# Own-row squares on ScalarE and 512-column products with the values in an eight-core attention and pooling block

**Profiler page.** How to read it: one execution, slowest core, us unless ns; L and a number is a source line. 1 busy time by engine, 2 the same in 40 slices (tenths; PEclk the granted TensorE clock), 3 DMA queues, 4 the chain that set the end, 5 groups by cost and what they waited for, 6 DMA issues and landing times.

```text
span 335.4 us, 5050 instructions; the slowest of 8 cores (332.4 to 335.4 us)
## 1 busy us (share of the span) xinstructions
PE 322.5 (96%) x1926; PEld 286.4 (85%) x1926; DVE 238.8 (71%) x333; ACT 187.1 (56%) x339; POOL 61.1 (18%) x62
## 2 busy tenths in 40 slices
PE   7999979999999999999999999999999999999990
PEld 5888858888889899999999989888888888888990
DVE  1777999658999797784796859987965476465411
ACT  4678974662763867454727475854653564445312
POOL 4000793400000020311284302000000030110300
PEclk9999999999999999999999999999999999999997
DMA  7999887063658665453343534758677657754044
GB/s 195 285 332 347 275 235 240 0 193 122 160 198 240 213 192 193 139 176 126 127 146 129 169 125 133 215 154 280 212 202 232 212 180 252 236 189 140 2 125 125
DMA packets 20056, 62.42 MB, mean 186 GB/s; under 512 B 2752, under 2 KB 3520, under 8 KB 19904
## 3 DMA queue, kind: packets, MB, share of 16 engines
q1 hardware_dynamic: 19888, 62.10, 59.5%
q10 hardware_dynamic: 144, 0.01, 0.0%
HBM read 60.00 MB, written 2.10 MB: 185 GB/s over the span
## 4 chain that ended last, share of the span: by engine, by line
PE 86%; DVE 5%; issue 3%; DMA 2%; ACT 1%; SPq 0%; ACTq 0%; POOLq 0%; POOL 0%; DVEq 0%
PE ps L1188 18%; PE ps L1087 15%; PE ps L1089 15%; PE ps L1088 15%; PE ps L1189 9%; DVE wl L791 2%; DMA raw<-in_weights 2%; DVE act L796 1%; PE ps L1150 1%; PE ps L1151 1%; PE ps L1292 1%; PE ps L1303 1%; PE ps L1305 1%; PE ps L1176 1%; PE ps L1291 1%
## 5 line engine op out<-in xcount | busy, mean ns | idle before, releaser
L791 DVE TENSOR_TENSOR wl<-raw,wh 128x1024 fp32r<-128x1024 f32 x71 | 93.9, 1330 | 37.1 <-ACT wh L535 36.9
L535 ACT ACTIVATE wh<-raw 128x1024 fp32r<-128x1024 f32 (+1 forms) x77 | 78.2, 1025 | 49.4 <-DMA raw<-in_weights 28.9
L1188 PE MATMUL ps<-act,wh 128*128 128x512 f32 x256 | 90.7, 397 | 0.0
L1189 PE MATMUL ps<-act,wl 128*128 128x256 f32 x256 | 72.0, 281 | 0.0
L1188 PEld LDWEIGHTS ps<-act,wh 128*128 128x128 f32 x256 | 48.1, 188 | 10.7 <-issue 0.2
L1189 PEld LDWEIGHTS ps<-act,wl 128*128 128x128 f32 x256 | 48.3, 189 | 0.0
L1087 PE MATMUL ps<-act,wl 128*128 128x258 f32 (+3 forms) x128 | 36.8, 288 | 0.0
L1089 PE MATMUL ps<-act,wh 128*128 128x258 f32 (+3 forms) x128 | 36.5, 285 | 0.0
L1088 PE MATMUL ps<-act,wh 128*128 128x258 f32 (+3 forms) x128 | 36.3, 284 | 0.0
L791 DVE TENSOR_TENSOR xw_l<-raw,xw_h 128x1024 fp32r<-128x1024 f32 x16 | 19.6, 1225 | 14.6 <-ACT xw_h L535 14.3
L535 ACT ACTIVATE xw_h<-raw 128x1024 fp32r<-128x1024 f32 x16 | 17.0, 1061 | 17.4 <-DMA raw<-in_weights 17.4
(11 more groups left out here) (183 smaller groups left out, 637.7 us busy)
## 6 DMA issues: line engine op xcount, KB each, us to landing
raw<-in_weights SPq DMA_DIRECT2D x87, 512.0 KB, 4.4
h<-in_weights SPq DMA_DIRECT2D x11, 512.0 KB, 12.3
h<-in_x_own SPq DMA_DIRECT2D x4, 512.0 KB, 5.8
out<-h SPq DMA_DIRECT2D x8, 256.0 KB, 3.9
raw<-in_weights SPq DMA_DIRECT2D x6, 256.0 KB, 5.8
xt<-in_x_t SPq DMA_DIRECT2D x6, 256.0 KB, 14.8
halo_t<-in_x_halo_t SPq DMA_DIRECT2D x4, 256.0 KB, 14.1
fg<-in_fgain SPq DMA_DIRECT2D x1, 1024.0 KB, 8.3
```

The lines of the kernel that those rows point to most:

```text
L535: return nc.scalar.activation(dst, src, ACT.Copy, scale=scale)
L791: tt(split_slot(n, wl, xw_l), raw_buf(n), split_slot(n, wh, xw_h).bitcast(F32), ALU.subtract).then_inc(w_low, 1)
L1188: mm(ps[:, bank, :], w_h, act[:, k, :, NEAR:COLS], start=k == 0, stop=False)
L1189: return mm(ps[:, bank, 0:TOK], w_l, act_h[:, k, NEAR:COLS], start=False, stop=k == KT - 1)
```

**Starting point.**

| what | us |
|---|---|
| median of 3 runs | 337.73 (337.7 to 339.99) |
| the profiled execution's own time | 337.21 |
| its span on the slowest core (core 0) | 335.4 |
| spans of the eight cores | 332.4 to 335.4 |
| PE busy | 322.5 (96%) |
| DVE busy | 238.8 (71%) |
| ACT busy | 187.1 (56%) |
| POOL busy | 61.1 (18%) |

**Task.**

```python
hn = rms_norm(h, norm_gain)                  # x * rsqrt(mean(x*x) + EPS) * gain
proj = hn @ w_in
q, k, v, g_attn, u_pool, g_pool = jnp.split(proj, splits, axis=-1)
# attention: each chunk of 64 tokens sees its own and the chunk before (a band of 128 keys),
# the 16 meta tokens, and a sink logit per head
p = softmax(concatenate([s_meta, s_band, sink_col], -1))
out_r = einsum('bckgqm,bmkd->bcqkgd', p_meta, vm) + einsum('bckgqs,bcskd->bcqkgd', p_band, v_band)
mix = concatenate([a * silu(g_attn), p * silu(g_pool)], -1)
h = h + mix @ w_out
out = rms_norm(h, final_norm_gain)[:, N_META:]
```

**Patch.**

1. *Own rows.* The squares of xt in place, POOL's seven own sums and PE's own-row sums go. x_own (tokens on partitions) is loaded into the space of xt, 1 MB for each of the two tiles of 128 tokens, on SP behind the loads of units 18 and 19 and when the low parts of x are done. At n = 16 ACT squares each block (128x2048) with a sum along the row, and DVE makes the mean squares in two instructions. The keys' moves and queries' high and low parts stand one unit later, table and value tiles in other banks of PSUM.
2. *Probabilities.* POOL's divide writes the meta columns of all eight pairs to p_meta first, then the band of each group. `probs` transposes the four band blocks and, in one transpose, the 64 columns of p_meta for four pairs. ACT and DVE write its high and low part to pr (64 rows each), and ACT makes the block diagonal pm of 128x512 from it with four copies scaled by a mask column (`meta_blocks`, one unit behind).
3. *Products.* v_hl holds the values' high and low part side by side. `attend` is three 512-column matmuls: p_h with both parts, p_l with the high part, pm with the meta values. The upper 64 rows of the result are the low part's share.
4. *Attended.* For each group ACT copies that share to pv_low, DVE adds it in two halves to att, and multiplies with the gate: three DVE instructions a group for one a window, and at ATTEND_AT + 1.

```diff
-SQUARES_AT = [6 + i for i in range(KT // 2)]
+OWN_AT = (KV_UNITS * 4 + 2, KV_UNITS * 4 + 3)
+SQUARES_AT = AT_Q1 + 2
-RSTD_AT = AT_Q1 + 2
+HALO_SUM_AT = AT_Q1 + 2
-PV_AT = [max(ATTEND_AT[c, KVH - 1], GATE_END[A_TILES - 1] + 2) + 1 for c in range(WINDOWS)]
+ATTENDED_AT = [ATTEND_AT[c, KVH - 1] + 1 for c in range(WINDOWS)]
...
 # SP
             for n in range(AT_Q1, UNITS):
                 load(n)
+                if n in OWN_AT:
+                    sp.wait_ge(x_lo, KT)
+                    t = OWN_AT.index(n)
+                    sp.dma_start(x_rows[:, t, :], x_own[t]).then_inc(own_in, 16)
...
 # POOL, divide(c)
+                scaled(p_meta[:, c % 2, :, :], slice(0, PAIRS), slice(BAND, KEYS))
                 for v in range(KVH):
                     js = slice(PPK * v, PPK * (v + 1))
-                    nc.gpsimd.tensor_tensor(
-                        prob(c)[:, js, :], prob(c)[:, js, :],
-                        stat[:, c % 2, 5, js].unsqueeze(2).broadcast_to([P, PPK, KEYS]), ALU.mult).then_inc(p_norm, 1)
+                    scaled(prob(c)[:, js, 0:BAND], js, slice(0, BAND))
...
 # ACT
+            def own_squares(t):
+                act.wait_ge(own_in, 16 * (t + 1))
+                here = x_rows[:, t, :]
+                nc.scalar.activation(here, here, ACT.Square, accum_out=own_sq[:, t:t + 1]).then_inc(own_done, 1)
...
+            def meta_blocks(c, v):
+                n = c * KVH + v
+                act.wait_ge(pr_lo, n + 1)
+                act.wait_ge(pr_hi, n + 1)
+                act.wait_ge(blk_ready, 2)
+                for j in range(PPK):
+                    last = copy(pm[:, ts(j, P)], pr[:].bitcast(F32), blk[:, j:j + 1])
+                last.then_inc(pm_ready, 1)
+            def attended_low(c, v):
+                n = c * KVH + v
+                act.wait_ge(pv_done, n + 1)
+                if n > 0:
+                    act.wait_ge(pv_added, 2 * n)
+                copy(pv_low[:], ps[DH:P, 7, :]).then_inc(pv_low_moved, 1)
...
 # DVE
-            def attended(c):
-                dve.wait_ge(pv_done, KVH * (c + 1))
-                m = mixed[:, 0:PAIRS, ts(c, CHUNK)]
-                stt(m, heads(ps[:, 7, :], PAIRS), 0.5, m, ALU.mult, ALU.mult).then_inc(pv_evac, 1)
+            def attended(c, v):
+                n = c * KVH + v
+                dve.wait_ge(pv_low_moved, n + 1)
+                by_half = ps[0:DH, 7, :].rearrange("p (j a c) -> p a j c", a=2, c=CHUNK)
+                low = pv_low[:].rearrange("p (j a c) -> p a j c", a=2, c=CHUNK)
+                for a in range(2):
+                    tt(att[ts(a, DH), :, :], by_half[:, a], low[:, a], ALU.add).then_inc(pv_added, 1)
+                dve.wait_ge(pv_added, 2 * (n + 1))
                 dve.wait_ge(g_silu, A_TILES)
+                m = mixed[:, PPK * v:PPK * (v + 1), ts(c, CHUNK)]
+                stt(m, att[:], 0.5, m, ALU.mult, ALU.mult).then_inc(pv_evac, 1)
...
 # PE, probs(c, v) and attend(c, v)
-                for j in range(PPK):
-                    last = tp(ps[0:META, 6, ts(j, P)], prob(c)[:, PPK * v + j, BAND:KEYS], ident[:])
-                last.then_inc(p_tp, 1)
+                tp(ps[0:DH, 6, 0:P], p_meta[:, c % 2, PPK * v:PPK * (v + 1), :].rearrange("p j m -> p (j m)"), ident[:]).then_inc(p_tp, 1)
...
-                for a in range(2):
...
-                    parts(o, v_h[:, c, cols], v_l[:, c, cols], half(p_h), half(p_l), a == 0, False)
-                    last = mm(o, vm[:, cols], half(pm, 96), start=False, stop=a == 1)
+                mm(o, v_hl[:, c, v, :, :].rearrange("p s d -> p (s d)"), p_h[:], start=True, stop=False)
+                mm(ps[0:DH, 7, :], v_hl[:, c, v, 0, :], p_l[:], start=False, stop=False)
+                pe.wait_ge(pm_ready, n + 1)
+                mm(o, vm_hl[:, v, :, :].rearrange("p s d -> p (s d)"), pm[:], start=False, stop=True).then_inc(pv_done, 1)
```

More of the change, by code:

```diff
@@ L184 @@
 ATTEND_AT = {(c, v): SCORES_AT[c] + 8 + 3 * v for c in range(WINDOWS) for v in range(KVH)}
-PV_AT = [max(ATTEND_AT[c, KVH - 1], GATE_END[A_TILES - 1] + 2) + 1 for c in range(WINDOWS)]
-MIX_AT = [max(PV_AT[2 * t + 1], SCORES_AT[-1] + 8) + 1 for t in range(TILES)]
+ATTENDED_AT = [ATTEND_AT[c, KVH - 1] + 1 for c in range(WINDOWS)]
+MIX_AT = [max(ATTENDED_AT[2 * t + 1], SCORES_AT[-1] + 8) + 1 for t in range(TILES)]
 POOLED_AT = [U_END[j] + 3 for j in range(U_TILES)]
 POOLED_HIGH_AT = [POOLED_AT[j] if j < 4 else max(POOLED_AT[j], PW_AT[0] + 1) for j in range(U_TILES)]
-SUM_ORDER = (("own", 1), ("halo", 1), ("own", 2), ("own", 3), ("own", 4), ("halo", 2), ("own", 5), ("own", 6),
-             ("own", 7), ("halo", 3))
-X_SUMS = len(SUM_ORDER)
+X_SUMS = HALO_STEPS - 1
 H_AT = [UNITS // 4 + 4 * i for i in range(2 * TILES)]
@@ L285, in build @@
         p_l = sb("p_l", [P, PPK * P], F32R)
-        pm = sb("pm", [96, PPK * P], F32R)
+        p_meta = sb("p_meta", [P, 2, PAIRS, META])
+        v_rep = sb("v_rep", [P, P // META, META])
+        pr = sb("pr", [P, P], F32R)
+        pm = sb("pm", [P, PPK * P], F32R)
+        blk = sb("blk", [P, PPK])
+        pv_low = sb("pv_low", [DH, PPK * P])
+        att = sb("att", [P, PPK, CHUNK])
         rope_k = sb("rope_k", [P, 2, 1 + TILES, KVH * DH])
@@ L369, in pool_tile_sums, with repeated @@
             return sum(i // 2 + 1 for i in range(j + 1))
[L371 to L377, removed]
+        def repeated(ps_rows):
+            return ps_rows.rearrange("p (v d) -> p v d", v=KVH)
         def key_parts(kwin):
@@ L444, in _ @@
             nc.gpsimd.memset(ones[:], 1.0).then_inc(zeroed, 1)
[L446 to L461, removed]
+            nc.gpsimd.memset(vm_hl[:, :, 1, :].bitcast(F32), 0.0).then_inc(zeroed, 1)
+            for i in range(1, HALO_STEPS):
+                if i > 1:
+                    pool.wait_ge(x_sums, i - 1)
+                pool.wait_ge(halo_sq, i + 1)
+                first = halo_t[:, 0:HALO_STEP, :] if i == 1 else halo_sum[:]
+                nc.gpsimd.tensor_tensor(halo_sum[:], first, halo_t[:, ts(i, HALO_STEP), :], ALU.add).then_inc(x_sums, 1)
             pool.wait_ge(zeroed, 1)
-            pool.wait_ge(x_ms, 1)
+            pool.wait_ge(x_ms, 2)
             nc.gpsimd.tensor_tensor(nrm[:, 1, :], nrm[:, 0, :], half_c[:], ALU.pow).then_inc(rstd_ready, 1)
             pool.wait_ge(rstd_ready, 1)
-            nc.gpsimd.tensor_copy(rstd_b, nrm[:, 1, :].unsqueeze(2).broadcast_to([P, 1 + TILES, P])
+            nc.gpsimd.tensor_copy(wide[:], nrm[:, 1, :].unsqueeze(2).broadcast_to([P, 1 + TILES, P])
                                   ).then_inc(rstd_wide, 1)
@@ L714, in _ @@
                     halo_squares(HALO_SQUARES_AT.index(n))
-                if n in SQUARES_AT:
-                    squares(SQUARES_AT.index(n))
+                if n == SQUARES_AT:
+                    for t in range(TILES):
+                        own_squares(t)
                 if n == AT["q", 0, Q_UNITS - 1] + 1:
@@ L944, in sums, with own_block @@
                 nc.vector.reciprocal(st[:, 5, :], st[:, 2, :]).then_inc(r_ready, 1)
+            def own_block():
+                dve.wait_ge(const_in, 16 * N_CONST)
+                for r in range(2):
+                    rows = ts(r, DH)
+                    nc.vector.tensor_reduce(blk[rows, :], ident[rows, rows].rearrange("p (j m) -> p j m", j=PPK), AX_X,
+                                            ALU.add).then_inc(blk_ready, 1)
             def probs_low(c, v):
                 n = c * KVH + v
-                dve.wait_ge(pm_hi, 2 * n + 1)
-                tt(pm[32:32 + META, :], ps[0:META, 6, :], pm[0:META, :].bitcast(F32), ALU.subtract)
+                dve.wait_ge(pr_hi, n + 1)
+                if n > 0:
+                    dve.wait_ge(pm_ready, n)
+                tt(pr[DH:P, :], ps[0:DH, 6, 0:P], pr[0:DH, :].bitcast(F32), ALU.subtract).then_inc(pr_lo, 1)
                 dve.wait_ge(pt_hi, n + 1)
@@ L1043, in _ @@
                 for c in range(WINDOWS):
-                    if n == PV_AT[c]:
-                        attended(c)
+                    for v in range(KVH):
+                        if n == ATTEND_AT[c, v] + 1:
+                            attended(c, v)
+                if n == SCORES_AT[0] + 1:
+                    own_block()
                 for t in range(TILES):
@@ L1194, in feature_unit @@
                 pe.wait_ge(w_low, n + 1)
-                if i == 0 and m == 1:
-                    pe.wait_ge(v_lo, 2)
                 if i == 0 and m < 2:
@@ L1217, in sums_of_squares @@
                 for s in range(HALO_STEP):
-                    mm(ps[:, 6, 0:2], halo_sum[:, s, :], ones[:, 0:2], start=s == 0, stop=s == HALO_STEP - 1)
-                for t in range(TILES):
-                    for s in range(2):
-                        last = mm(ps[:, 6, ts(1 + t, 2)], sq_sum[:, s, ts(t, P)], ones[:, 0:2], start=s == 0, stop=s == 1)
+                    last = mm(ps[:, 6, 0:2], halo_sum[:, s, :], ones[:, 0:2], start=s == 0, stop=s == HALO_STEP - 1)
                 last.then_inc(x_sums, 1)
```

113 lines of the change are left out of this document (58 added, 55 removed).

**Forecast.** PE, busy 96% of the span, was taken as the bound. Core 6's 334.8 - 5.3 of PE work + 2.8 of waits = 332.3 us of span; with 1.8 around it and 0.5 to the median, 334.6 us, range 331.2 to 337.6.

**Outcome.** The edit saved 0.6% of the run time.

Over 20 runs of each kernel the median went from 338.24 to 336.24 us; the ratio is 0.994, with a 95% interval of 0.9925 to 0.9956, so 1.5 to 2.5 us were won where 3.1 had been forecast (334.6). The profiled execution took 335.39 us for a span of 333.5.

A forecast was written before the change was run, and what follows sets the result against it.

The forecast's parts named there:

- 2.8 lost: New PE waits in attention: 0.3 before window 3, 1.1 for the divide, 1.4 for pm of (3,0).
- the stall: PE's 2.1 us wait on core 0, fourth key/value unit; removal worth 0.6; rival that it stays: 335.2 us, chance 0.05.
- the last piece: Last 512 output columns, from unit 94; no step of the prediction had a wait for late weight splits there.
- PE's work, 5.3 us less: PE executes less: own-row sums 0.89, products with the values 2.0, meta transposes 2.4 us.
- The wait for the divide, 1.1 us: Group (3,0): attended part of (2,0) ahead of the maxima delays POOL's divide; PE waits 1.0 to 1.1 us.
- The wait for pm of (3,0), 1.4 us: Window 3: pooled moves end at 213.9, four copies at 215.3; PE's third attend matmul, due at 213.9, waits 1.4 us.
- Elsewhere 0.3: Six groups before window 3: block-diagonal copies mostly hidden by three units' distance; 0.3 us in all, ends 0 and 1.0.
- the signs of being wrong: PE waits at rstd transposes or in windows 0 to 2, late gate-stretch low splits, or L1021 over 1 us beside the divide.
- L796 near 0.9 throughout: Sign of being right: DVE's paired L796, slowed to 2.96 us beside POOL's own-row sums, stays near 0.9.
- Own rows in time: Second x_own megabyte lands at 57.6, slack 1.2 us at rstd transposes, cost nothing; late-landing rival 340.0 us, chance 0.07.
- L1021 held beside POOL: Rival: new attended product at (2,1) held by POOL's divide, 0.84 us more, 335.4 us; chance 0.06. The sum counted nothing.
- From 48 us on the time is what PE has to execute: Between 48 us and the end, PE cuts count in full until a splitting or attention step becomes late.

The follow-up runs named there:

- own rows alone: Kernel before with only the own rows' part (second x_own load, two long ACT squares, no own sums on POOL and PE), attention as before; ratio 0.9939.
- four buffers: Changed kernel with four raw buffers for weights instead of three, and eight early ones instead of seven; ratio 0.9866 to the kernel before.
- the best version: Changed kernel with two moved steps (DVE's attended part, ACT's block-diagonal copies) and four raw weight buffers; ratio 0.9795 to the kernel before, 330.81 us.
- the block diagonal first: Changed kernel with four raw weight buffers and ACT's four block-diagonal copies moved ahead of the same step's pooled moves; ratio 0.9837 to the kernel before.
- two moves in the order: Changed kernel with DVE's attended part of (2,0) behind window 3's maxima and ACT's block-diagonal copies ahead of the pooled moves; ratio 0.9854 with three raw buffers.

**Why the prediction was right, and where it missed.**

The direction, the size within its range and the two waits at (3,0) came as told. The forecast was 1.1 us more than was won, and by its steps this is what happened. From unit 14 to 94 it had 5.3 won and 2.8 lost, 2.5 net, and 2.9 came; the stall was put at 0.6, and own rows alone won 1.2 beside PE's work; the last piece was put at nothing, and four buffers priced it at 2.5. These add up to 1.6 won, within the measured 1.5 to 2.5. That the forecast lay no further off is in part luck: two terms too careful stood against the one that was missing.

- *PE's work, 5.3 us less.* Own rows 0.89 (19.38 to 18.49 in stage 14 to 20), as read from the earlier trace rows. All of it shows where nothing waits, in the best version: 14 to 94 took 246.4 against 252.0, 5.6 us. The 0.3 over the forecast are the transposes, worth 0.33 a group by starts (0.30 taken).
- *The wait for the divide, 1.1 us.* It was 1.2 in the view of waits, on all eight cores. That the attended part ahead of the maxima makes it was shown by moving it. POOL's first piece took 0.47 (0.4 taken), the two halves 1.22 and 1.28 (1.1).
- *The wait for pm of (3,0), 1.4 us.* Same mechanism, mis-sized: 0.7 in the view, on all cores. The view counts from the end of the row before, and matmuls overlap; by starts the third product came 1.07 us behind the second, where 0.23 is the pace, and the next matmul 0.1 late, so 0.95 was lost. The four copies cost 1.28 (1.4 taken), and the pooled moves began earlier than the sum had: at 208.35 on core 2, 1.9 us ahead of where PE, had it gone on, would have started the third product (210.27), and not 1.5:

```profile
207.40 1.05 ACT L535 ACTIVATE wh<-raw 128x1024 fp32r<-128x1024 f32 x1
208.35 1.55 ACT L535 ACTIVATE mixed<-ps,pscale 128x256 f32<-128x256 f32 x4
209.78 1.28 ACT L535 ACTIVATE pm<-pr,blk 128x128 fp32r<-128x128 f32 x4
```

- *Elsewhere 0.3.* Right in size. All eight cores lost 0.34 us for pm at (1,1), where the view of waits lists nothing: the third product started 0.45 behind the second, not 0.23, while the row of the second still ran. With the block diagonal first this is gone, the 0.35 us in 36 to 53. On core 2:

```profile
162.62 0.39 PE L1363 MATMUL ps<-p_l,v_hl 128*64 128x512 f32 x1
163.07 0.50 PE L1365 MATMUL ps<-pm,vm_hl 128*128 128x512 f32 x1
```

  Two cores lost 0.9 and 0.5 more at (0,1). Waits in windows 0 to 2 were among the signs of being wrong; they came, and small.
- *The stall of the fourth key/value unit, 0.6 us.* Mis-sized. I read it as core 0's and took the next core's span for what comes after. It wanders, so its removal is worth more on the slowest core: own rows alone won 2.1 us, of which 0.9 is PE's work. "L796 near 0.9 throughout" did not come: a halo add of POOL still meets one pair (L819 now), on core 2

```profile
37.63 1.92 DVE L819 SCALAR_TENSOR_TENSOR act<-xt,gain_c,act 128x256 fp32r<-128x256 f32 x2
...
37.05 1.83 POOL L458 TENSOR_TENSOR halo_sum<-halo_t 128x512 f32<-128x512 f32 x1 [35.77 <-ACT halo_t L567]
```

  but without own sums no core had the wait.
- *Own rows in time.* Right in the end, by another way than I had it. The squares took 1.90 each, and PE came to the rstd transposes without a wait; on core 2:

```profile
58.15 1.90 ACT L573 ACTIVATE xt<-xt 128x2048 f32<-128x2048 f32 x1
...
60.04 1.90 ACT L573 ACTIVATE xt<-xt 128x2048 f32<-128x2048 f32 x1
...
63.31 1.29 POOL L463 COPY wide<-nrm 128x384 f32<-128x384 f32 x1
...
66.16 0.49 PE L1375 MATMUL ps<-ident,wide 128*128 128x128 f32 x3
```

  1.6 us of slack where I had 1.2. But the loads took 16.4 us to land, twice what I took:

```profile
xt<-in_x_own SPq DMA_DIRECT2D x2, 1024.0 KB, 16.4
```

  They were issued at 39.6 and 41.4 and overlapped, so the second landed at 59.7 us, where I had 57.6 and needed 61.1: two errors, the length and the order, that nearly cancelled. On core 2 ACT did not stand ahead of either square; on cores 0 and 1 it did, with 0.9 and 1.0 us of slack left to PE. On core 0:

```profile
60.45 1.92 ACT L573 ACTIVATE xt<-xt 128x2048 f32<-128x2048 f32 x1 [0.36 <-DMA xt<-in_x_own]
```

- *L1021 held beside POOL.* It stood at 0.42 to 0.43 at (2,1), and nothing was lost there, as the sum had it. It was held at group (0,0) (the one whose products shows), beside the divide of window 1, where I had not looked, on all eight cores. On core 0:

```profile
136.31 2.22 POOL L503 TENSOR_TENSOR prob_b<-prob_b,stat 128x512 f32<-128x512 f32 x2
...
136.63 1.00 DVE L1021 SCALAR_TENSOR_TENSOR mixed<-att,mixed 128x256 f32<-128x256 f32 x1
```

  By the Trainium skill, "SBUF — State Buffer", section "Who interferes with whom", a VectorE instruction with two SBUF inputs contends with a GpSimd one that reads SBUF. The row at (0,0) agrees: 1.00 in place of 0.42. At (2,1) it started 0.1 us before the end of the first of POOL's two halves, so there was next to nothing to wait for.
- *What no step had.* "From 48 us on the time is what PE has to execute" was true of the kernel before, but I had not asked how far ahead of PE the splits of the last units were. They led by 1.8 to 6.8 us at unit 101 on the eight cores, and the lead is not one that a faster PE keeps. The fourth buffer prices it at 2.5 us. The trace shows up to 2.9 on a core in the last piece, of which 1.1 came back, as the end behind the last matmul took 8.1 us instead of 9.2; the 0.7 between 1.8 and 2.5 lies within the intervals, and the starts of the two traces (50.7 and 49.9) differ as much.
- *Slips without weight.* PE is busy 1.7 times as long as ACT, not twice, and the sum for the pooled moves comes to 212.3, not 212.4.

**What to carry to other kernels.**

Where PE is full, a cut in its work is won only as far as every later supply has a lead; measure the lead of the last stage's operands on every core before counting the gain. A wait that shows on one core of eight in one trace may be a wait that falls on any core in each execution, and then the slowest core pays it every time. Take the price of a wait from the starts of the work behind it, as a view of idle time can leave out a part, or all of it. When an engine is given more instructions, look for what they now stand in front of: two moves in the order turned the stage 53 to 70 from 0.9 us longer than before to 1.4 us shorter.

**What the runs showed that was not expected.**

The end of the kernel was shorter where the cores came to it apart. From the last matmul to the end took 7.9 to 8.2 us on all cores of the changed kernel, whose cores spread over 4.4 us, and 9.0 to 9.8 with four buffers, spread over 1.3; the median time from issue to landing of a 256 KB store was

```profile
out<-h SPq DMA_DIRECT2D x8, 256.0 KB, 3.2
```

in the former, on the page, and 4.5 on the slowest core of the latter. That the stores of eight cores hinder each other would explain it and was not tried; own rows alone, with cores 3.5 us apart, took 8.0 to 10.0, so the spread of the spans alone does not tell it.
